# First microseconds of an eight-core trunk kernel: input loads and state-space tables in another order

### What is the reference?

```python
z  = rmsnorm(x, norm1_g) @ w_in        # -> q (8x64) | k (2x64) | v | u (512) | gates
q  = rmsnorm(q, q_norm_g);  k = rmsnorm(k, k_norm_g)
attn = windowed_attention(q, k, v)     # ALiBi, sinks
# state-space branch: 32 groups of 16 channels, 64 complex states each
step = exp(log_step); mag = exp(lam_re * step)
ar, ai = mag * cos(lam_im * step), mag * sin(lam_im * step)
bb = complex(cr, ci) * b               # cr, ci from ar, ai, lam
h[t] = a * h[t-1] + bb @ u[t];  y = Re(c @ h) + d * u
x += (sigmoid(ga) * (attn @ w_ao) + sigmoid(gs) * (glu(gelu(y)) @ w_so)) @ w_out
x += relu(rmsnorm(x, norm2_g) @ w_up)**2 @ w_down
```

### Which lines change?

The identity gets a semaphore of its own, on which only TensorE waits. The load of `tab_b` is issued ahead of X, that of `tab_c` behind it, each with its own semaphore. ScalarE does the exponentials and sines of the tables before the squares of X and the exponentials of the biases after them. VectorE's order becomes angles, `tables_b`, normalization of block 0, keys and queries of block 0, `tables_c`. The scratch tiles of the tables move from R2 to H, because R2 then holds the queries.

```diff
-        TQ1 = [r2_flat[:, 0:1024].bitcast(F32), bm_flat[:, 0:512]]
-        TQ2 = [r2_flat[:, 1024:2048].bitcast(F32), bm_flat[:, 512:1024]]
+        TQ1, TQ2 = [h_flat[:, 0:512], bm_flat[:, 0:512]], [h_flat[:, 512:1024], bm_flat[:, 512:1024]]
...
             sp.dma_start(out=TS[:, 0:3, :], in_=tab_p[0].rearrange("p (a s) -> p a s", a=3)).then_inc(tab_in, 16)
+            sp.dma_start(out=BI_IN[0][:, :, :], in_=tab_b[0].rearrange("p (c n) -> p c n", c=2)).then_inc(tabx_in, 16)
             for i in range(4):
                 sp.dma_start(out=X[:, 2 * i:2 * i + 2, 0:512], in_=xt[:, 2 * i:2 * i + 2, 0:512]).then_inc(x0_in[i], 16)
+            sp.dma_start(out=CI_IN[0][:, :, :], in_=tab_c[0].rearrange("p (c n) -> p c n", c=2)).then_inc(tabc_in, 16)
...
-            sp.dma_start(out=ident[:], in_=c_ident[:, :]).then_inc(par_in, 16)
+            sp.dma_start(out=ident[:], in_=c_ident[:, :]).then_inc(ident_in, 16)
...
-                    table_inputs(0)
...
-            w.wait_ge(par_in, 32)
+            w.wait_ge(ident_in, 16)
...
-            act.wait_ge(par_in, 32)
-            act.activation(out=par[:, P_ESK:P_DSK], in_=par[:, P_ESK:P_DSK], func=AF.Exp).then_inc(eb_made, 1)
-            act.wait_ge(bias_in, 32)
-            act.activation(out=EBc[:], in_=BIASC, func=AF.Exp).then_inc(eb_made, 1)
-            act.activation(out=EBn[:], in_=BIASN, func=AF.Exp).then_inc(eb_made, 1)
             for l in range(L):
                 if l == 0:
                     tables_first(l)
+                    act.wait_ge(par_in, 16)
+                    act.activation(out=par[:, P_ESK:P_DSK], in_=par[:, P_ESK:P_DSK], func=AF.Exp).then_inc(eb_made, 1)
+                    tables_trig(l)
                     for i in range(8):
                         if i % 2 == 0:
                             w.wait_ge(x0_in[i // 2], 16)
                         sq_piece(NUM[l, 0, "ss", i, 0], 0, i)
-                        if i == 3:
-                            tables_trig(l)
                     rs(NUM[l, 0, "ss", 7, 0], subs_of(0), sum_banks(0))
+                    act.wait_ge(bias_in, 32)
+                    act.activation(out=EBc[:], in_=BIASC, func=AF.Exp).then_inc(eb_made, 1)
+                    act.activation(out=EBn[:], in_=BIASN, func=AF.Exp).then_inc(eb_made, 1)
...
-                w.wait_ge(tabx_in, 32 * (l + 1))
+                w.wait_ge(tabx_in, 16 * (l + 1))
...
                 w.wait_ge(ph_step, tab_mark["ph", l])
+                w.wait_ge(tabc_in, 16 * (l + 1))
...
                 if b == 0 and l == 0:
-                    for x in range(len(units)):
-                        qk_norm(l, b, x)
                     for _ in tables_t(l):
                         pass
...
-            dve.wait_ge(par_in, 32)
+            dve.wait_ge(par_in, 16)
...
                     for _ in tables_angles(l):
                         pass
+                    for _ in tables_b(l):
+                        pass
                     norm(lambda k: XNS[0][:, k, 0:512], 0, P_G1 + 8 * l)
-                    for _ in itertools.chain(tables_b(l), tables_c(l)):
+                    for x in range(5):
+                        qk_norm(l, 0, x)
+                    for _ in tables_c(l):
                         pass
-                    w.wait_ge(ph_step, tab_mark["ph", l])
                     w.wait_ge(eb_made, 4)
                     tables_magt()
```

More of the change, by code:

```diff
@@ L373, in build_program @@
         PHs32 = xn_flat[1][:, 0:4096].bitcast(F32).rearrange("p (s j) -> p s j", s=16)
-        r2_flat = R2[:, :, :].rearrange("p a b -> p (a b)")
         up_flat = UP[:, :, :].rearrange("p s j -> p (s j)").bitcast(F32)
@@ L397, in build_program @@
         par_in = sem("par_in")
+        ident_in = sem("ident_in")
         bias_in = sem("bias_in")
@@ L401, in build_program @@
         tabx_in = sem("tabx_in")
+        tabc_in = sem("tabc_in")
         eb_made = sem("eb_made")
@@ L517, in table_inputs @@
                 sp.dma_start(out=BI_IN[l][:, :, :], in_=tab_b[l].rearrange("p (c n) -> p c n", c=2)).then_inc(tabx_in, 16)
-                sp.dma_start(out=CI_IN[l][:, :, :], in_=tab_c[l].rearrange("p (c n) -> p c n", c=2)).then_inc(tabx_in, 16)
+                sp.dma_start(out=CI_IN[l][:, :, :], in_=tab_c[l].rearrange("p (c n) -> p c n", c=2)).then_inc(tabc_in, 16)
             def turn_u(b):
```

### Where does the old version spend its time?

How to read it: one execution, slowest core, us unless ns; L and a number is a source line. 1 busy time by engine, 2 the same in 40 slices (tenths; PEclk the granted TensorE clock), 3 DMA queues, 4 the chain that set the end, 5 groups by cost and what they waited for, 6 DMA issues and landing times.

```text
span 2270.2 us, 33760 instructions; the slowest of 8 cores (2257.2 to 2270.2 us)
## 1 busy us (share of the span) xinstructions
PE 1847.6 (81%) x10736; PEld 1020.9 (45%) x10878; DVE 1206.1 (53%) x2249; ACT 694.3 (31%) x1185; POOL 697.6 (31%) x959
## 2 busy tenths in 40 slices
PE   0358788887676889999998788888767689999998
PEld 0144343444452445555554334344445245555554
DVE  2948485855533456573444858584553344444444
ACT  1224454443223211111224545443422221111111
POOL 2700414150221236743333040414022123333332
PEclk9758899998888999999999799999888799999999
DMA  8434744333341115544212243433334012222224
GB/s 201 135 73 81 178 123 130 94 105 100 81 96 44 34 18 80 95 79 74 53 38 67 71 116 110 124 109 105 100 81 102 19 27 36 37 37 37 37 38 153
DMA packets 82890, 188.19 MB, mean 83 GB/s; under 512 B 32544, under 2 KB 35360, under 8 KB 82528
## 3 DMA queue, kind: packets, MB, share of 16 engines
q0 software_dynamic: 43568, 143.85, 28.7%
q1 hardware_dynamic: 39152, 42.18, 6.0%
HBM read 214.96 MB, written 36.73 MB: 111 GB/s over the span
## 4 chain that ended last, share of the span: by engine, by line
PE 64%; DVE 15%; issue 6%; ACT 6%; DMA 3%; SPq 3%; POOLq 1%; POOL 1%; DVEq 0%; ACTq 0%; another core or an unknown queue 0%
PE PS L621 57%; DVE a_R L1300 2%; DMA a_UY<-a_UP 1%; SPq L567 1%; DVE b_XN L1303 1%; DVE XN L1303 1%; ACT SQ L1012 1%; DMA ident<-c_ident 1%; PE PS L631 1%; POOLq L483 1%; DVE a_Ma L1300 1%; PE PS L730 1%; DVE a_Xc L1503 1%; DVE a_GA L1300 1%; DVE a_Y L1303 1%
## 5 line engine op out<-in xcount | busy, mean ns | idle before, releaser
L1300 DVE TENSOR_TENSOR X<-X,PS 128x512 f32<-128x512 f32 (+2 forms) x720 | 425.0, 594 | 488.5 <-PE PS L621 478.7
L621 PE MATMUL PS<-XN,wr 128*128 128x512 bf16 (+2 forms) x2463 | 515.4, 363 | 98.8 <-DVE XN L1303 35.9
L621 PE MATMUL PS<-b_H,wr 128*128 128x512 bf16 (+1 forms) x2516 | 479.8, 348 | 41.1 <-DVE X L1300 38.5
L1971 POOL TENSOR_TENSOR b_H<-b_R 128x512 bf16<-128x512 bf16 (+1 forms) x320 | 293.1, 919 | 639.1 <-ACT b_R L1242 638.2
L1242 ACT ACTIVATE b_R<-PS 128x512 bf16<-128x512 f32 (+1 forms) x320 | 167.1, 522 | 799.9 <-PE PS L621 770.1
L621 PEld LDWEIGHTS PS<-XN,wr 128*128 128x128 bf16 x2512 | 251.2, 102 | 327.6 <-issue 125.1
L621 PE MATMUL PS<-b_XN,wr 128*128 128x512 bf16 (+1 forms) x2028 | 359.0, 335 | 16.0 <-DVE b_XN L1303 14.4
L621 PEld LDWEIGHTS PS<-b_H,wr 128*128 128x128 bf16 x2560 | 250.0, 99 | 260.0 <-issue 58.3
L621 PEld LDWEIGHTS PS<-b_XN,wr 128*128 128x128 bf16 x2048 | 201.5, 99 | 167.1 <-issue 21.7
L1860 POOL DMA_DIRECT2D wr<-wab x154 | 83.2, 542 | 541.8 <-PE PS L621 418.4
L621 PE MATMUL PS<-a_GA,wr 128*128 128x512 bf16 (+2 forms) x626 | 129.6, 359 | 5.9 <-POOL a_GA L1951 3.9
(11 more groups left out here) (204 smaller groups left out, 1889.4 us busy)
## 6 DMA issues: line engine op xcount, KB each, us to landing
wr<-wab POOLq DMA_DIRECT2D x154, 512.0 KB, 4.2
wr<-wf POOLq DMA_DIRECT2D x64, 512.0 KB, 7.2
wr<-wa POOLq DMA_DIRECT2D x22, 512.0 KB, 9.2
wab<-wr SPq DMA_DIRECT2D x22, 512.0 KB, 8.5
wab<-wa POOLq DMA_DIRECT2D x22, 512.0 KB, 6.0
yt<-X SPq DMA_DIRECT2D x3, 2048.0 KB, 8.0
X<-xt SPq DMA_DIRECT2D x2, 2048.0 KB, 20.5
X<-xt SPq DMA_DIRECT2D x1, 2304.0 KB, 30.3
```

The costliest lines, as they stand in the source:

```text
L621: mm = pe.matmul(out, lhsT=lh, rhs=rh, start=(i == 0), stop=(i == m))
L1300: return dve.tensor_tensor(out=out, in0=a, in1=b, op=o)
L1971: pool.tensor_tensor(out=B["H%d" % (x % 2)][:, j, 0:wd], in0=R[:, 0:wd], in1=R[:, 0:wd], op=ALU.mult).then_inc(hf_done, 1)
```

### What were the times without the change?

| | before |
|---|---|
| time, median of 3 runs | 2267.91 us (lowest 2266.86) |
| the profiled execution's own time | 2271.48 us |
| its span, slowest core | 2270.2 us (cores: 2257.2 to 2270.2) |
| TensorE busy | 1847.6 us, 81% of the span |
| VectorE busy | 1206.1 us, 53% |
| ScalarE busy | 694.3 us, 31% |
| GpSimd busy | 697.6 us, 31% |
| 0 to 56 us: TensorE, VectorE busy; DMA share | 4.42, 13.47 us; 0.89 |
| 56 to 110 us | 20.59, 49.73 us; 0.44 |
| 110 to 170 us | 29.71, 30.02 us; 0.35 |
| 170 to 230 us | 49.63, 48.59 us; 0.43 |

### Did it help?

The kernel now needs 0.7% less time.

| | before | after |
|---|---|---|
| time, median | 2267.91 us (3 runs), 2272.6 us (5 runs) | 2253.66 us (5 runs) |
| ratio to before | | 0.993, 95% interval 0.9911 to 0.995 |
| the profiled execution's own time | 2271.48 us | 2252.73 us |
| its span, slowest core | 2270.2 us | 2251.5 us |
| cores | 2257.2 to 2270.2 us | 2240.2 to 2251.5 us |

The medians over five runs include executions in which the cores of a die ran longer at a lower granted clock; the ratio, and every mean over runs further down, leaves these out. It is a gain of 0.7%, about 16 us.

The account below looks back on a forecast made before the run. VectorE's chain of tables was taken to bound the kernel where the change acts; angles 30 us earlier, partly lost to the new order, would start everything behind the lag table 15 to 20 us earlier: 2250 us, range 2238 to 2263.

Parts of the forecast that it names:

- the angles of the tables: VectorE's first table step: starts at 4.8 us instead of 34.5, so ends near 26 us instead of 55.5.
- The gain at the front: 30 us gained by the early angles don't reach TensorE's first projection; block 0 is normalized at about 66 to 69 us.
- The first key: On VectorE: its inverse root comes 22 us after block 0's normalization, at 88 to 91 us; before, normalized at 121.47.
- the last of the five units of keys and queries: On VectorE after the first key: five units at about 2 us each end at 97 to 100 us.
- The term that was mis-sized: TensorE's lag table: starts at 116 to 120 us instead of 135.4, its length unchanged at 10.7 us.
- the 15 to 20 that were forecast: Everything behind the lag table and TM, with their 10.7 and 7.8 us unchanged, starts 15 to 20 us earlier.
- The gain was to be kept behind the scan's start: Behind the lag table TensorE is busy over 80% of the time and should keep the 15 to 20 us.
- The way to a loss: Granted clock, 0.917 on the slowest core, falls by 1% as TensorE starts dense work earlier: about 2275 us.
- VectorE would idle until the first key: After block 0's normalization at about 66 to 69 us, VectorE idles until the first key's root at 88 to 91.

### Why was the prediction right?

The prediction gave 2250 us with a range of 2238 to 2263; the changed kernel took 2253.66 us in the median, 0.993 of the time before (0.9911 to 0.995). The main cause of the gain is that ScalarE and VectorE no longer wait for the identity matrix, which lay behind X in the load queue: the angles of the tables end at 24.3 us instead of 55.5. With that one wait put back, and the new order and loads kept, the kernel took 1.0097 of the time before (1.0061 to 1.0133), and the scan, which the tables hold up, began 32.8 us later than in the changed kernel. With the early start and VectorE's old order the kernel took 2252.06 us, and the scan began 20.2 us earlier than before. The new order of the work on VectorE, the other half of the change, gives part of that back: with it the scan began 12.9 us earlier than before.

Point by point:

- The angles of the tables were to end near 26 us; they ended at 24.3, mostly because the table parameters landed 1.85 us after their issue on the core shown, and not 3.3.
- The gain at the front was not to reach TensorE's first projection, because the input table runs beside GpSimd's phases and the normalization comes after it. That held: 67.6 us, before 63.9. A step of that table took 1.35 to 1.58 us beside GpSimd's large operations; in a run with the old order and the early start, where the table came after GpSimd was done, it took 0.70. The Trainium skill says in "SBUF — State Buffer", section "Who interferes with whom", that a VectorE instruction with two SBUF inputs contends with a GpSimd instruction that reads SBUF. The trace agrees: the two engines start their steps in turn, and GpSimd's own 128x512 multiply took 1.04 us with VectorE idle and 1.30 beside it.
- The first key was to be normalized at 88 to 91 us, the last of the five units of keys and queries at 97 to 100, and the lag table to start at 116 to 120: measured 90.4, 99.1 and 118.8.
- The term that was mis-sized is the lag table. It was carried over at 10.7 us and took 13.8, since TensorE had been idle for 15.9 us before it and the granted clock was 0.50, the level of 1.2 GHz, through all of it; before, the mean over it was 0.66. That it is the clock is shown core by core: over the eight cores of both traces the lag table's time multiplied with the clock over it is 6.9 to 7.2 us. With keys and queries put back behind the output table TensorE had no such gap, the mean clock was 0.65, and the lag table took 10.9 us. The Trainium skill's "TensorE: Matmul & The Clock Gate", section "What's actually happening", says that the array is at half clock unless it has been busy. That fits these rows. The lag table started 16.1 us earlier in the mean of the cores, as forecast, and the scan only 12.9 us earlier, and not the 15 to 20 that were forecast.
- The gain was to be kept behind the scan's start. It was. In the two traces what follows the scan's start took 2106.3 us in the mean of the cores, against 2110.6 before, but the traced execution of before was a long one: 2264.3 us in the mean of its cores, where seven further runs gave 2260.3. With the means over runs in place of the single executions, and the scan's start taken from the traces, 2104.2 us are left for the changed kernel and 2106.5 for that of before, and the kernels of the experiments lie between 2104.9 and 2108.3. So nothing shows that this part changed.
- The way to a loss, a granted clock lower by 1% over the whole kernel, did not come: it was 0.922 to 0.926 by core, against 0.917 to 0.923 before.

What the prediction saw without asking what it cost: it said that VectorE would idle until the first key, and it did, for 23.0 us, with the output table's 19.8 us of ready work behind that key in its program. With keys and queries put back behind the output table and everything else as changed, the table ran inside that wait, the first key came at 91.1 us instead of 90.4, the scan began 17.6 us earlier than in the changed kernel, and the kernel took 2239.85 us, 0.9869 of the time before (0.9848 to 0.989). That part of the change therefore costs some 14 us by the medians. It looked useful in the old trace because the keys' roots were ready at 85.7 us and used only at 121.5; but there the whole table chain was late, and once it starts early, the key is what is late. The other move, the input table ahead of the normalization, does gain once keys and queries stand last: the scan began at 133.6 us with the normalization first (2252.06 us for the kernel) and at 123.3 with the table first (2239.85 us), because VectorE otherwise waits 21.5 us for X's root, which is more than the 13.7 us by which that table is longer beside GpSimd.

### What carries over to other kernels?

When a chain of work is moved forward, look again at the order behind it: an operation whose input now comes late must not stand ahead of work that is ready, for VectorE didn't pass it by here in 23.0 us of waiting. Count the gain at the point where the chains of all engines meet (here the lag table and the scan), not at the operation that was freed. Take the length of a TensorE stage from a stretch at the clock it will have: the lag table behind an idle gap was 3.1 us longer here than in its old place. When a shared wait is taken apart, ask of each engine whether it needs what it waits for: in the changed kernel TensorE's first products still began only at 37.8 us, with the identity, which it first reads in the transposes at 96. Another small load on which TensorE waits was in at 34.4 us, so by an estimate from these rows this held X's root up by some 3 us; the input table, busy until 57 us, hid it here, and no run took it away.

### What did the runs show that was not expected?

- The lag table, 64 float32 products of 32 columns, took 13.8 us at a granted clock of 0.50 throughout, 10.7 us at a mean of 0.66 and 8.8 to 8.9 us at 0.81: its time goes as one over the mean clock, small products or not.
- In the table chain beside GpSimd's phases a step of VectorE ended some 0.55 us after the GpSimd operation that it had met (33.95 and 33.40, 35.40 and 34.85 us in the changed kernel), less than the 0.70 us that it takes alone; so the rows show that the engines hold each other up, and not that the second to come is held up for the whole of its step.
- The normalization of block 0, eight scalar-tensor-tensor operations of 128x512, took 8.2 us before, mostly beside GpSimd operations of 128x256, and 13.75 us (1.7 each) when it ran beside GpSimd's largest phase operations; a later one of the same form (start 155.17 us, changed kernel) took 0.75 us with GpSimd idle.
